# Moving the load of X ahead of two constants, and the first weight split ahead of the ada rows on ScalarE

### What is the reference?

```python
silu_c = jax.nn.silu(c)
silu_cc = jax.nn.silu(c_ctx)
mod_lat = (silu_c @ ada_w[i] + ada_b[i])[:, None, :]
mod_ctx = (silu_cc @ ada_w[i] + ada_b[i])[None, None, :]
sh1, sc1, g1, sh2, sc2, g2 = jnp.split(mod_lat, 6, axis=-1)
h_lat = modulate(rmsnorm(x, norm_g[i, 0]), sh1, sc1)
h_ctx = modulate(rmsnorm(xc, norm_g[i, 0]), csh1, csc1)
...
q, k, v, u, g = jnp.split(h_lat @ w_in, splits, axis=-1)
```

### Which lines change?

It does two things in the opening. On ScalarE's DMA queue X is issued right behind `vec`, ahead of `ones` and `flip`. In ScalarE's program the split of the first weight slot (`split_first`, two activations into `w_hi` that wait for the slot's load) stands ahead of all eight ada copies, where it stood between the sixth and the seventh. The programs of the other engines are unchanged.

```diff
         def load_constants(act):
             act.dma_start(vec[:], t["vec"]).then_inc(s_vec, 16)
+            act.dma_start(X[:, :, :], t["x"]).then_inc(s_x, 16)
             for name, dst in CONSTS:
                 act.dma_start(dst[:], t[name]).then_inc(s_const, 16)
-            act.dma_start(X[:, :, :], t["x"]).then_inc(s_x, 16)
...
         def _(act):
             load_constants(act)
             act_c(act)
-            act_norm(act, 0, meanwhile=lambda: (act_ada(act, 0, 6), split_first(act), act_ada(act, 6, ADA_FIRST)))
+            act_norm(act, 0, meanwhile=lambda: (split_first(act), act_ada(act, 0, ADA_FIRST)))
```

### What did one profiled run look like?

How to read it: one execution, slowest core, us unless ns; L and a number is a source line. 1 busy time by engine, 2 the same in 40 slices (tenths; PEclk the granted TensorE clock), 3 DMA queues, 4 the chain that set the end, 5 groups by cost and what they waited for, 6 DMA issues and landing times.

```text
span 2229.4 us, 34578 instructions
## 1 busy us (share of the span) xinstructions
PE 2040.4 (92%) x13471; PEld 1780.4 (80%) x13471; DVE 1228.8 (55%) x1706; ACT 965.2 (43%) x1527; POOL 458.7 (21%) x430
## 2 busy tenths in 40 slices
PE   3999969999999699999799979998899999789997
PEld 1776637777778499899799969987799989379996
DVE  0545465533454645676576766566644457865443
ACT  2634444322332421286574543466443342655343
POOL 2200014410442000021042410000073500007180
PEclk9999989999999899999899989999899999579999
DMA  9531314455432142223345445432355544023552
GB/s 302 185 119 56 136 55 170 164 173 202 171 102 97 41 149 81 83 84 113 101 159 184 165 137 188 153 112 78 114 173 173 179 137 152 1 76 132 173 170 92
DMA packets 44431, 297.00 MB, mean 133 GB/s; under 512 B 5200, under 2 KB 6480, under 8 KB 12048
## 3 DMA queue, kind: packets, MB, share of 16 engines
q1 hardware_dynamic: 36144, 245.38, 32.2%
q10 hardware_dynamic: 6336, 44.65, 5.8%
q0 software_dynamic: 1824, 5.16, 0.7%
HBM read 294.13 MB, written 1.05 MB: 132 GB/s over the span
## 4 chain that ended last, share of the span: by engine, by line
PE 82%; DVE 8%; ACT 4%; DMA 3%; POOL 2%; issue 2%; SPq 0%; ACTq 0%; POOLq 0%; DVEq 0%
PE acc L437 22%; PE acc L439 21%; PE acc L438 21%; DMA w_raw<-in_w_hyb_g 2%; PE acc L432 2%; PE wk L548 2%; PE acc L433 2%; PE acc L434 2%; PE wk L673 1%; PE wk L1407 1%; DVE w_lo L374 1%; PE wk L569 1%; DVE rstd L709 1%; ACT w_hi L365 1%; PE wk L1137 1%
## 5 line engine op out<-in xcount | busy, mean ns | idle before, releaser
L437 PE MATMUL acc<-Hhi,w_hi 128*128 128x272 f32 (+2 forms) x2320 | 748.9, 323 | 54.9 <-DVE Hlo L716 38.2
L374 DVE TENSOR_TENSOR w_lo<-w_raw,w_hi 128x1024 fp32r<-128x1024 f32 (+1 forms) x468 | 601.7, 1326 | 305.0 <-ACT w_hi L365 304.6
L439 PE MATMUL acc<-Hhi,w_lo 128*128 128x272 f32 (+2 forms) x2320 | 730.1, 315 | 0.0
L438 PE MATMUL acc<-Hlo,w_hi 128*128 128x272 f32 (+2 forms) x2320 | 728.9, 314 | 0.0
L365 ACT ACTIVATE w_hi<-w_raw 128x1024 fp32r<-128x1024 f32 (+1 forms) x468 | 451.3, 1013 | 381.7 <-PE acc L439 300.8
L437 PEld LDWEIGHTS acc<-Hhi,w_hi 128*128 128x128 f32 x2320 | 446.3, 192 | 99.5 <-issue 59.1
L439 PEld LDWEIGHTS acc<-Hhi,w_lo 128*128 128x128 f32 x2320 | 445.7, 192 | 22.2
L438 PEld LDWEIGHTS acc<-Hlo,w_hi 128*128 128x128 f32 x2320 | 446.9, 193 | 20.6 <-issue 0.2
L437 PE MATMUL acc<-Fhi,w_hi 128*128 128x272 f32 (+2 forms) x864 | 268.6, 311 | 6.8 <-POOL Flo L877 4.3
L439 PE MATMUL acc<-Fhi,w_lo 128*128 128x272 f32 (+2 forms) x864 | 266.6, 309 | 0.0
L438 PE MATMUL acc<-Flo,w_hi 128*128 128x272 f32 (+2 forms) x864 | 265.8, 308 | 0.0
(11 more groups left out here) (326 smaller groups left out, 2641.2 us busy)
## 6 DMA issues: line engine op xcount, KB each, us to landing
w_raw<-in_w_ffn_in SPq DMA_DIRECT2D x44, 1024.0 KB, 4.8
ada_ring<-in_w_ada ACTq DMA_DIRECT2D x40, 1024.0 KB, 4.8
w_raw<-in_w_mlp_in SPq DMA_DIRECT2D x32, 1024.0 KB, 4.8
w_raw<-in_w_mlp_out SPq DMA_DIRECT2D x32, 1024.0 KB, 4.8
w_raw<-in_w_ffn_out SPq DMA_DIRECT2D x32, 704.0 KB, 4.1
ada_first<-in_w_ada SPq DMA_DIRECT2D x8, 1024.0 KB, 31.5
w_raw<-in_w_ret_v SPq DMA_DIRECT2D x8, 1024.0 KB, 4.8
w_raw<-in_w_ret_g SPq DMA_DIRECT2D x8, 1024.0 KB, 4.8
```

The costliest lines, as they stand in the source:

```text
L374: dve.tensor_tensor(w_lo[:, r, a:b], w_raw[:, r, a:b], w_hi[:, r, a:b].bitcast(F32), ALU.subtract).then_inc(lo_done, 1)
L437: pe.matmul(o, w_hi[:, r, w], x_hi(k), start=k == 0, stop=False)
L438: pe.matmul(o, w_hi[:, r, w], x_lo(k), start=False, stop=False)
L439: mm = pe.matmul(o, w_lo[:, r, w], x_hi(k), start=False, stop=k == last)
```

### What were the times without the change?

| what | value |
|---|---|
| median of three runs | 2231.76 us (2231.2 to 2235.08) |
| profiled execution, its own time | 2231.2 us |
| span of that execution | 2229.4 us |
| TensorE matmul busy | 2040.4 us, 92% |
| VectorE busy | 1228.8 us, 55% |
| ScalarE busy | 965.2 us, 43% |
| GpSimd busy | 458.7 us, 21% |
| chain that ended last | PE 82%, DVE 8%, ACT 4%, DMA 3% |

### What was expected?

TensorE's path, with the opening ending on the first weight tile's load, was taken to bound the kernel: 2231.8 + 9.2 (six ada round trips) + 1 (clock) = 2242 us, range 2238.5 to 2246.5.

### Did it help?

Slower: a run takes 0.78% more time than it did.

The changed kernel took 2250.45 us, median of four runs (2247.86 to 2252.84), against 2233.42 us before (2231.2 to 2237.27) in the same comparison. The ratio is 1.0078 with a 95% interval of 1.0059 to 1.0096, so it is slower by 17 us, 0.8%. The forecast was 2242 us.

A forecast was written before the change was run, and what follows sets the result against it.

The forecast's parts named there:

- the bound: Whole kernel: TensorE carries 82% of the chain of waits, so time lost in the opening reaches the end almost whole.
- six more round trips behind the wait: Opening: ada rows 2 to 7 follow the split, which still waits for its load at 53.1 us; +9.2 us.
- moving X buys nothing measurable: Opening: X is asked for some 0.9 us earlier, but its squares and norm had about 10 us of slack; no gain.
- the clock, put at +1 us: TensorE after about 11 us idle: low clock lengthens the first ada round trips; net +1 us, between -1 and +4.
- the low stretch: TensorE at 0.61 of full clock, before from 57 to 60.5 us; claimed to move from the flips to the first round trips.

### Why was the prediction right on the wait and wrong on the clock?

**The main cause.** ScalarE waits for the first weight slot's load before it copies any ada row, the rows that TensorE needs for its next steps. So six of the eight ada round trips move behind the wait, which costs about 9 us, and TensorE idles for 11.03 us, its clock falls to half, and these round trips and most of the flips run at half clock, which costs 7 us in the medians. With the reordered split alone the kernel took 2251.15 us against 2234.33 us before (ratio 1.0073), with the reordered load of X alone 2231.97 us (ratio 0.9993). With the whole change and TensorE kept busy by unused matmuls during the wait it took 2243.48 us. With the whole change and the weight slot loaded first, so that the wait is gone, it took 2236.44 us. The whole change without additions took 2250.45 us.

**Right: the bound.** The forecast held that the opening's path ends on the first weight slot, that TensorE's path carries on to the end, and that a delay there comes through. The first bias flip came 16.3 us later in the trace (72.86 against 56.54 us) and the kernel took 17.0 us longer.

**Right: six more round trips behind the wait, 6 x 1.54 = 9.2 us.** A round trip is a product on TensorE, a copy on ScalarE and a turn into columns on TensorE, 1.54 us at full clock. With the idle filled by unused matmuls, so that the clock stayed full, the first projection started at 67.89 us, against 58.93 us in the kernel with only the load of X moved: 9.0 us. In time that kernel stood 9.2 us above before by the medians (2243.48 against 2234.33 us), 10 us by the ratio of 1.0045.

**Right: moving X buys nothing measurable,** but not quite by the forecast's working. It reckoned with 0.9 us of earlier issue. The squares of X in fact started 10.6 us earlier (21.48 against 32.03 us) in the changed kernel, and the constant `flip`, now behind X, held the sum over the squares to 31.55 us, against 32.81 us before. The split of the first weight slot started 1.4 us earlier in the trace (51.79 against 53.16 us), but with X in its old place and only the split reordered it also started earlier, at 52.38 us; no measured time shows a gain.

**Wrong: the clock, put at +1 us, measured at 7 us.** This one term puts the time outside the range: with 7 us in its place the forecast's sum is 2248.0 us, and from the 2233.4 us that the kernel before took in the comparison it is 2249.6 us. The forecast saw that an idle of 11 us would lower the clock, but it let the low stretch fall only on the first round trips, as short as the one seen before between 57 and 60.5 us, and let the flips afterwards run at full clock. Neither held. The clock stood at 0.50 from about 47 to 77 us, so all six round trips took 2.81 us instead of 1.54 us, which is 6 x 1.27 = 7.6 us. Filling the idle gave back 9.15 us at the first projection (77.04 to 67.89 us), 10.0 us between the two traced executions (2253.68 and 2243.67 us) and 7.0 us in the medians (2250.45 to 2243.48 us).

The trace adds up: 9.2 us for six round trips at full clock, 7.6 us for the half clock under them, 0.8 us for the same under the last columns (1.80 us, 1.05 us before), less 1.4 us for the earlier start of the split, is 16.2 us of the 16.3 us at the first flip. The flips add little to it. They took 4.88 us at half clock, 4.11 us before, where the clock was down for part of them too, and 2.82 us at full clock; but at full clock the first projection then waited 1.14 us for VectorE, so that from the first flip to it there were 3.97 us (63.92 to 67.89 us) against 4.32 us at half clock (72.72 to 77.04 us).

No row of the kernel before showed this ladder at half clock; the ladder entered it at 1.00 and kept it. After the idle the ladder held TensorE busy in 17.00 of 17.00 us by the profile and the clock stayed at 0.50; it came up at about 77 us, while the flips of 128x512 ran. The Trainium skill, "TensorE: Matmul & The Clock Gate", Part 1, says that "the default state is throttled, and activity releases the throttle". The fall in the idle agrees with it (0.50 from 47 us on, with TensorE idle since 43.1 us). The ladder does not, if activity is what the profile counts as busy.

### What carries over to other kernels?

An in-order engine should not be made to wait for a late load ahead of small steps that other engines need; put the wait behind as many of those steps as fit in front of it, or bring the load forward. Price an idle that you add on TensorE twice: once for what it pushes back, and once for what follows at half clock, and don't take it for granted that the clock is back after a few microseconds. Here a chain of small matmuls with copies between them, busy throughout by the profile, stayed at half clock from its first step to its last. And when a large transfer is moved ahead of small ones in one queue, look at who needs the small ones, and whether a shared semaphore makes it wait for more than it reads.

### What did the runs show of the hardware that was not expected?

- The ladder of small products (eight ada slots, each a product on TensorE, a copy on ScalarE and a turn into columns on TensorE) never brought the clock up: entered at half it stayed at 0.50 throughout (55 to 72 us in the changed kernel). Entered at full clock it stayed at 1.00 before (42 to 54 us) and with the idle filled (54 to 64 us), but not with the weight slot loaded first (next point). A step took 1.54 us or 2.81 us accordingly.
- A short idle can be followed by a fall of the clock, or not. With the weight slot loaded first an idle of 1.18 us ended at 43.81 us and the clock fell to 0.50 at about 46 us, 2 us after the ladder resumed; in the kernel before an idle of 1.88 us ended at 55.48 us and the clock fell at about 58 us. With only the load of X moved, an idle of 1.76 us at the same place was followed by no fall. With two matmuls placed over the idle of 1.18 us the clock stayed at 1.00. This is one trace each, so that the two matmuls kept it up is not shown.
- Extra matmuls whose results nobody uses made the changed kernel 7.0 us faster.
- Constants of 64 KB that stood behind the 2 MB of X on one queue landed late: `flip` landed 29.3 us after its issue when it stood behind X, and 19.2 us after it when it stood ahead of X.
